# First expert block fed from on-chip rows by products with a table of ones, router products tile by tile

### Which function is being tuned?

```python
def _layer(x, cond, ...):
    h = _rmsnorm(x, p['g_pre_mix'][l]) * (1.0 + sc1) + sh1
    y, s_f, s_b = _mixer(h, s0_f, s0_b, n_seg, l, p)           # ends with @ w_out
    x = x + gt1 * _rmsnorm(y, p['g_post_mix'][l])
    h = _rmsnorm(x, p['g_pre_ffn'][l]) * (1.0 + sc2) + sh2
    y = _moe(h, l, p)
    return x + gt2 * _rmsnorm(y, p['g_post_ffn'][l]), s_f, s_b

def _moe(h, l, p):
    lg = t @ w_router_grp + b_router_grp          # 4 groups, the best one is taken
    le = t @ w_router_exp + b_router_exp          # 4 experts a group, the best two are taken
    ...                                           # softmaxes, gates
    for e in range(16):
        he = silu(t @ w_exp_gate[e]) * (t @ w_exp_up[e])       # 2048 -> 512
        out = out + gates[:, e:e + 1] * (he @ w_exp_down[e])   # 512 -> 2048
```

### What does the change do?

1. The router's 16 products over 384 tokens become three sets of 16 over 128 tokens, each behind the turns of its tile: turns of tiles 0 and 1, router of tile 0, turns of tile 2, router of tiles 1 and 2.
2. VectorE makes a table `r_here` (128 x 3 x 64) that has a one where a token goes to a row of block 0. TensorE multiplies columns of `h_tm` with it (16 sets of three products, `choose_rows`), which picks and turns the 64 rows in one step. The first gather and its turns go; the gathers begin with block 1.
3. The two weight loads that waited for the first gather wait for `choose_rows` instead.
4. VectorE applies the gate row to the last column block of tile 2 one tile earlier, and computes the pair weights behind `r_pair` rather than ahead of it. A count of blocks less one is put into `tab_i` for the last wait on the gathers.

```diff
+            def route(t):
+                wait_read(pe, "act", f"h2T{t}2")
+                wait_read(pe, "dve", f"h2T{t}3")
+                ...
+                toks = slice(t * P, (t + 1) * P)
+                for k in range(KT):
+                    j = k % 4
+                    m = mm(ps[32 * j:32 * j + 32, 5, toks], wr[:, k, :], hT[:, k, toks], start=(k < 4),
+                           stop=(k >= KT - 4), skip_group_check=True)
+            turn_h2(0)
+            turn_h2(1)
+            route(0)
+            turn_h2(2)
+            route(1)
+            route(2)
...
+            def choose_rows(i):
+                ...
+                for q in range(8):
+                    k = 8 * i + q
+                    for t in range(NT):
+                        m = mm(ps[:, 2 + i, q * BLK:(q + 1) * BLK], h_tm[:, t, k:D:KT], r_here[:, t, :], start=(t == 0),
+                               stop=(t == NT - 1), skip_group_check=True)
+                m.then_inc(S("x_turns"), 1)
+            pe.sem_inc(S("x_turns"), 1)
+            wait_read(pe, "act", "h223")
+            pe.wait_ge(S("first_rows"), 1)
+            choose_rows(0)
             pe.wait_ge(S("slots_ready"), 1)
             ...   # index products
+            choose_rows(1)
...
-            pe.wait_ge(S("x_gathered"), 16)
-            turn_rows()
...
             sp.wait_ge(S("h_stored"), 16 * NT)
-            sp.wait_ge(S("x_gathered"), 16)
+            sp.wait_ge(S("x_turns"), 3)
             load_weights(0, 5)
             load_weights(1, 0)
...
-            with pool.Fori(0, nblk) as b:
+            with pool.Fori(1, nblk) as b:
                 fetch(b)
...
+                if t == 1:
+                    weigh_rows(3, 2)
...
             step(ve.tensor_reduce(r_sl, r_one.rearrange("p r t e -> p (r t) e"), AX.X, ALU.add))
             for i in range(2 * NT):
+                v.op(ve.tensor_scalar(r_tok[:, i, :], pos_row, r_sl[:, i:i + 1], float(-BLK), ALU.subtract, ALU.is_equal))
+            v.sync()
+            v.op(ve.tensor_tensor(r_here, r_tok[:, 0:NT, :], r_tok[:, NT:2 * NT, :], ALU.add), S("first_rows"))
+            for i in range(2 * NT):
```

More of the change, by code:

```diff
@@ L168, in build @@
         wpair = sb("wpair", [P, 2, NT])
-        tab_i = sb("tab_i", [P, NE], I32)
+        tab_i = sb("tab_i", [P, NE + 1], I32)
         idx_i = sb("idx_i", [BLK, MAXB + 1], I32)
@@ L259, in build @@
         small(NT * EPG * NG)
+        r_here = small(NT, BLK)
         junk = region(25600, DV)
@@ L728, in _, with turn_h2 @@
                     out_half(nb, kh)
-            for t in range(NT):
+            def turn_h2(t):
                 pe.wait_ge(S("x2_scaled"), t + 1)
@@ L738, in _ @@
                     m.then_inc(filled(key), 1)
[L740 to L748, removed]
+            def route(t):
+                wait_read(pe, "act", f"h2T{t}2")
+                wait_read(pe, "dve", f"h2T{t}3")
+                if t == 0:
+                    pe.wait_ge(S("in_router"), 64)
+                    take(pe, 5, "routerT", ("act",))
+                toks = slice(t * P, (t + 1) * P)
[3 more added lines that the diff above has]
+                           stop=(k >= KT - 4), skip_group_check=True)
+                if t == NT - 1:
+                    m.then_inc(filled("routerT"), 1)
+            turn_h2(0)
[4 more added lines that the diff above has]
+            route(2)
             def turn_back(t):
@@ L787, in turn_rows @@
                     m.then_inc(S("x_turns"), 1)
+            def choose_rows(i):
+                last = used[2 + i][-1]
+                for r in uses[last][1]:
+                    wait_read(pe, r, last)
+                for q in range(8):
[8 more added lines that the diff above has]
+            choose_rows(0)
             pe.wait_ge(S("slots_ready"), 1)
@@ L795, in _ @@
             m.then_inc(filled("index"), 1)
-            wait_read(pe, "act", "h223")
+            choose_rows(1)
             pe.wait_ge(S("tables_ready"), 1)
@@ L803, in _ @@
                 pe.sem_inc(S(f"used{j}"), 1)
-            pe.sem_inc(S("x_turns"), 1)
-            pe.wait_ge(S("x_gathered"), 16)
-            turn_rows()
             def weights_in(e, j):
@@ L826, in expert_block @@
                                 m.then_inc(S(f"used{2 * kh + which}"), 1)
-                pe.wait_ge(S("x_gathered"), b * 16 + 32)
+                pe.wait_ge(S("x_gathered"), b * 16 + 16)
                 pe.nop(nofuse=True)
@@ L1060, in fetch @@
                 nc.gpsimd.tensor_copy(idx_now[:, :], idx_i[:, bass.ds(b, 1)]).then_inc(S("idx_in"), 1)
-                pool.wait_ge(S("idx_in"), b + 1)
+                pool.wait_ge(S("idx_in"), b)
                 pool.nop(nofuse=True)
@@ L1074, in gather_y @@
                                                 ).then_inc(S(f"y_gathered{t}{r}"), 16)
-            with pool.Fori(0, nblk) as b:
+            with pool.Fori(1, nblk) as b:
                 fetch(b)
             pool.wait_ge(S("in_gate"), 16 * NT)
-            pool.wait_ge(S("x_gathered"), nblk * 16)
+            stored = pool.value_load(tab_i[0:1, NE:NE + 1], min_val=NE - 1, max_val=MAXB - 1)
+            pool.wait_ge(S("x_gathered"), stored * 16)
             pool.nop(nofuse=True)
@@ L1734, in h_columns2, with weigh_rows @@
                                               ALU.mult, ALU.add), freed("dve", f"h2T{t}{g}") if i == 3 else None)
+            def weigh_rows(nb, t):
+                js = slice(nb * NCOL, (nb + 1) * NCOL)
+                b = read(dve, f"wo{nb}_{t}")
+                v.op(ve.tensor_tensor(y_sb[:, t, js], y_sb[:, t, js], ps[:, b, :], ALU.mult), freed("dve", f"wo{nb}_{t}"))
             def norm_tile(t):
@@ L1762, in _ @@
                     mod_row(5)
-                js = slice(nb * NCOL, (nb + 1) * NCOL)
                 for t in range(NT):
-                    b = read(dve, f"wo{nb}_{t}")
-                    v.op(ve.tensor_tensor(y_sb[:, t, js], y_sb[:, t, js], ps[:, b, :], ALU.mult), freed("dve", f"wo{nb}_{t}"))
+                    if (nb, t) != (3, 2):
+                        weigh_rows(nb, t)
                     if nb == 3:
@@ L1817, in _ @@
             first_largest(r_ex[:, 0], r_oh[:, 1], r_m2)
[L1819 to L1823, removed]
             for r in range(2):
@@ L1829, in _ @@
             step(ve.tensor_tensor(r_pair, r_one[:, 0], r_one[:, 1], ALU.add), S("pairs_ready"))
+            step(ve.tensor_tensor(r_t1, r_m2, r_top, ALU.add))
+            step(ve.reciprocal(r_t1, r_t1))
+            step(ve.tensor_tensor(r_pg, r_pg, r_t1, ALU.mult))
+            step(ve.tensor_tensor(wpair[:, 0, :], r_pg, r_top, ALU.mult))
+            step(ve.tensor_tensor(wpair[:, 1, :], r_pg, r_m2, ALU.mult))
             b = read(dve, "rank")
@@ L1853, in _ @@
                                       ALU.is_equal, ALU.mult), S("slots_ready") if i == 2 * NT - 1 else None)
-            v.op(ve.tensor_copy(tab_i[:, :], r_end), S("tables_ready"))
+            v.op(ve.tensor_scalar(tab_i[:, NE:NE + 1], r_end[:, NE - 1:NE], -1.0, None, ALU.add))
+            v.sync()
+            v.op(ve.tensor_copy(tab_i[:, 0:NE], r_end), S("tables_ready"))
             v.op(ve.tensor_copy(slot_i.rearrange("p r t -> p (r t)"), r_sl))
```

### What did one profiled run look like?

One profiled execution on the slowest core, in us unless ns is written; L12 is line 12 of the kernel. 1 busy time (PEld: TensorE's weight loads), 2 busy tenths in 40 slices (PEclk: granted clock), 3 DMA queues, 4 the chain that ended last, 5 costly groups with the idle time before them and its releaser, 6 DMA issues.

```text
span 1616.1 us, 13844 instructions
## 1 busy us (share of the span) xinstructions
PE 1395.9 (86%) x5196; PEld 645.6 (40%) x5196; DVE 743.7 (46%) x1245; ACT 239.1 (15%) x390; POOL 76.8 (5%) x127
## 2 busy tenths in 40 slices
PE   2678799999999979999999999589889988999881
PEld 0135354443555535555544444433333333333330
DVE  0136788988676578879793822500000000000005
ACT  1210220100011011211112001411101110111113
POOL 4000000000001000000000000000000000000001
PEclk9799899999999989999999999789998988999895
DMA  9995267767449542322227731999999999999985
GB/s 334 415 357 189 98 214 260 256 212 266 156 165 334 181 137 94 122 65 85 79 78 286 242 114 38 407 353 411 401 364 383 397 406 402 389 395 402 409 348 198
DMA packets 131198, 421.92 MB, mean 261 GB/s; under 512 B 8129, under 2 KB 73892, under 8 KB 113252
## 3 DMA queue, kind: packets, MB, share of 16 engines
q1 hardware_dynamic: 118100, 375.78, 61.4%
q0 software_dynamic: 6656, 32.61, 6.1%
q10 hardware_dynamic: 6384, 12.73, 2.2%
HBM read 409.53 MB, written 23.09 MB: 268 GB/s over the span
## 4 chain that ended last, share of the span: by engine, by line
PE 51%; DMA 24%; DVE 18%; issue 3%; ACT 3%; ACTq 0%; SPq 0%; POOLq 0%; DVEq 0%; POOL 0%
PE ps L494 14%; DMA s_mem<-in_w_exp_gate 12%; PE ps L823 11%; PE ps L497 10%; DMA s_mem<-in_w_ada 9%; DVE s_mem L1439 8%; PE ps L843 6%; DVE s_mem L1613 2%; PE ps L441 1%; PE ps L663 1%; DMA s_mem<-in_hy_freq 1%; DVE s_mem L1585 1%; PE ps L614 1%; PE ps L625 1%; PE ps L634 1%
## 5 line engine op out<-in xcount | busy, mean ns | idle before, releaser
L1439 DVE SCALAR_TENSOR_TENSOR s_mem<-s_mem,s_sT 128x512 f32<-128x512 f32 x480 | 339.4, 749 | 53.6 <-DMA s_mem<-in_w_ada 42.0
L494 PE MATMUL ps<-s_mem 128*128 128x384 f32 x1024 | 343.6, 493 | 1.1 <-DVE s_mem L1470 1.1
L497 PE MATMUL ps<-s_mem 128*128 128x512 f32 x768 | 336.1, 597 | 0.7 <-ACT s_mem L1256 0.7
L823 PE MATMUL ps<-s_mem 128*64 128x512 f32 x1152 | 263.6, 614 | 31.3 <-DMA s_mem<-in_w_exp_gate 30.7
L494 PEld LDWEIGHTS ps<-s_mem 128*128 128x128 f32 x1024 | 194.0, 192 | 142.0 <-issue 18.0
L497 PEld LDWEIGHTS ps<-s_mem 128*128 128x128 f32 x768 | 145.0, 191 | 182.0 <-issue 181.1
L823 PEld LDWEIGHTS ps<-s_mem 128*64 128x64 f32 x1152 | 89.6, 142 | 202.7 <-issue 201.8
L843 PE MATMUL ps<-s_mem 128*64 128x512 f32 x576 | 154.8, 699 | 9.3 <-DVE s_mem L1876 9.3
L1874 DVE TENSOR_TENSOR s_mem<-s_mem,ps 64x512 f32<-64x512 f32 x18 | 12.2, 680 | 324.1 <-ACT s_mem L1330 324.1
L843 PEld LDWEIGHTS ps<-s_mem 128*64 128x64 f32 x576 | 46.0, 159 | 105.0 <-issue 93.0
L1879 DVE COPY s_mem<-ps 128x512 f32<-128x512 f32 x18 | 12.4, 691 | 158.4 <-PE ps L843 158.4
(11 more groups left out here) (258 smaller groups left out, 938.9 us busy)
## 6 DMA issues: line engine op xcount, KB each, us to landing
s_mem<-in_w_ada SPq DMA_DIRECT2D x128, 512.0 KB, 4.8
s_mem<-in_w_exp_up SPq DMA_DIRECT2D x32, 2048.0 KB, 31.9
s_mem<-in_w_exp_gate SPq DMA_DIRECT2D x32, 2048.0 KB, 26.1
s_mem<-in_w_exp_down SPq DMA_DIRECT2D x32, 2048.0 KB, 30.5
s_mem<-in_w_in SPq DMA_DIRECT2D x24, 2048.0 KB, 9.1
s_mem<-in_w_ada SPq DMA_DIRECT2D x16, 2048.0 KB, 12.6
s_mem<-in_w_out SPq DMA_DIRECT2D x8, 2048.0 KB, 8.1
y_slots<-s_mem ACTq DMA_DIRECT2D x36, 256.0 KB, 11.1
```

What stands on the lines that cost most here:

```text
L494: m = mm(ps[:, banks[m_], 0:TOK], v[:, k, m_ * P:(m_ + 1) * P], hT[:, kk, :], start=(kk == 0), stop=(kk == KT - 1))
L497: m = mm(ps[:, banks[m_], :], hT[:, kk, m_ * P:(m_ + 1) * P], v[:, k, :], start=(kk == 0), stop=(kk == KT - 1))
L823: m = mm(ps[half, 0, :], hgT[:, kh * 8 + k, :], weights(e, 2 * kh + which)[:, k, :], start=(kh + k == 0), stop=(kh * 8 + k == KT - 1), ski ...
L1439: v.op(ve.scalar_tensor_tensor(out=o, in0=w, scalar=scale, in1=o, op0=ALU.mult, op1=ALU.add), S("piece_used") if last else None)
```

### How fast was the old version?

| | |
|---|---|
| median of 3 runs | 1617.66 us |
| profiled execution, its own time | 1617.95 us |
| its span | 1616.1 us |
| PE busy | 1395.9 us (86%) |
| DVE busy | 743.7 us (46%) |
| mean DMA rate | 261 GB/s |

### What was expected?

The weights' DMA stream was taken as the bound, with about 4 us lost; block 0 starting some 3 us earlier would move the end by 2 to 4 us, giving 1614.8 us, between 1610.8 and 1618.8.

### Faster or slower?

New time over old: 1.0043, so close to no change.

The changed kernel takes 1624.58 us (median of 7 runs, 1617.85 to 1632.07); the kernel before, in the same series, takes 1616.45 us (median of 7, 1614.82 to 1619.17). The ratio is 1.0043, with a 95% interval of 1.0026 to 1.006: some 7 us slower, where 1614.8 us was forecast. The profiled execution is the fastest of the seven (1617.85 us, span 1616.0 us). The weights' stream, the loads of the experts' weights that SyncE issues one behind the other, starts in it at 1003.46 us, in the trace of before at 1006.28, so times of the two traces are best counted from that start.

A forecast was written before the change was run, and what follows sets the result against it.

The forecast's parts named there:

- The weights' stream is the bound, and only its idle time counts.: From 1006 us on, DMA share about 1.0; the change counts only by wasted DMA time, about 4 us in all.
- The router by tiles and VectorE's order give some 4.5 us ahead of the rank products.: Router's last wait: 4.48 us become about 2; VectorE's earlier weighing saves about 1 more, the later pair weights 1.
- A picking instruction takes 0.126 us, 12 us in all.: Block 0's 48 float32 products, 96 instructions, priced like rank products: about 12 us, 6 ahead of index products, 6 behind.
- The loads go out at about 1053 us in place of 1054.86.: Two waiting weight loads go out at about 1053 us, not 1054.86; block 0 starts some 3 us earlier.
- The case of a slower kernel: Clock 0.50 from 1042 us: 0.17 us each, 96 take 16 us, loads 2 us later, end 1620 us; chance 0.07.
- The gather goes, and with it 4.79 us.: Ahead of block 0, the first gather of 4.79 us, its issue and its 16 turns go.

The follow-up runs named there:

- changed, second series: The changed kernel run once more with no edit, against the kernel before: 1623.33 us (5 runs), ratio 1.0031.

### Why was the prediction wrong?

The forecast was 1614.8 us, between 1610.8 and 1618.8; the changed kernel took 1624.58 us where the one before took 1616.45. The main cause of the measured slowdown is the length of the products that pick the rows of block 0. Their 96 instructions take 21.3 us (10.63 and 10.70), the two 2 MB weight loads that overwrite the rows must wait for them, and the weights' stream, which bounds this half of the kernel, has nothing to do for about 12 us. With the gather of block 0 put back alone the kernel took 1617.89 us where the one before took 1618.81 and the changed one 1623.33; with two thirds of the products left out, and every wait and gather where the change has them, it took 1611.72 where the one before took 1616.22.

The traces tell the same in one column. The stretch begins 40 us behind the first load of the expert weights and is 22 us long; its idle time is (1 - DMA share) x 22. Before and after:

```profile
1046.28:1068.28 22.00, 13.34 (x64) 5.68 (x65) 1.22 (x8) 1.19 (x2) 2.35 (x4) 0.66 0.87 328
1043.46:1065.46 22.00, 21.31 (x95) 16.84 (x96) 1.21 (x8) 1.19 (x2) 1.18 (x2) 0.53 0.46 180
```

The last column but one is the profiled execution's own length from that first load to its end.

| kernel | load goes out, us behind the stream's start | DMA share | idle, us | from the stream's start to the end, us | time against before (ratio) |
|---|---|---|---|---|---|
| before | 48.6 | 0.87 | 2.9 | 609.8 | 1 |
| changed | 55.4 | 0.46 | 11.9 | 612.5 | 1.0043 |
| changed, second series | 55.7 | 0.46 | 11.9 | 613.3 | 1.0031 |
| gather put back | 48.3 | 0.84 | 3.5 | 610.6 | 0.9994 |
| spare products ahead | 59.8 | 0.25 | 16.5 | 624.0 | 1.0085 |
| a third of the products | 40.9 | 1.01 | 0 | 602.9 | 0.996 |

0.1% is 1.6 us. 9.0 us more of idle time made the kernel 5 to 7 us slower, 13.6 us more 13.8 us slower, 2.9 us less 6.5 us faster: the order holds, the kernel with the gather put back being level with the one before within the noise, and the sizes within some 4 us. The profiled executions alone fit less well: their lengths from the stream's start differ from the 609.8 us of before by 2.7 and 3.5, 14.2 and -6.9 us. So the idle stretch gives the sign and the order of the times, and a part of their size stays open. A little of it is that the 40 us ahead of this stretch are used better after the change (share 0.98 and 0.99, before 0.96). There is idle DMA time further on too (before: share 0.71 from 1200 to 1210 us), which may take up a part of a delay or add to it; how much is open.

Point by point:

- **The weights' stream is the bound, and only its idle time counts.** Right in sign and order, as the table shows; in size only within some 4 us.
- **The router by tiles and VectorE's order give some 4.5 us ahead of the rank products.** Right, and a little low: 5.0 us, with the last tile's router products at 1.08 us where about 2 were put. The picking products began 32.4 us behind the stream's start (1035.89 - 1003.46), where some 34 was forecast.
- **A picking instruction takes 0.126 us, 12 us in all.** This is the step that failed: the term for the picking products was put at little more than half of what it is. An instruction takes 0.222 us, and all of them 21.3 us. The price was taken from the small products of the kernel before that count the ranks, which have weights of 128 x 128 too, but neighbouring ones, and which ran at a granted clock of 1.00 (the first of the two lines below). The picking products ran at 0.50, and take every sixteenth column. Each of the two differences alone is enough for the doubling, which is why removing one at a time changed nothing: every sixteenth column at a clock of 1.00 cost 0.20 to 0.22 us, neighbouring columns at 0.50 cost 0.218, and only neighbouring columns at 1.00 cost 0.107.
- **The loads go out at about 1053 us in place of 1054.86.** Wrong by that term: they go out at 1058.88 us, in a trace whose stream even began 2.8 us sooner. Counted from the stream's start that is 55.4 us where 46.7 was forecast, 8.7 us later: the 9.3 us that the products took beyond the forecast, less the 1.3 us by which they began sooner, and some 0.7 us between them. The start of block 0 moved with it, to 1059.47 us from 1057.53.
- **The case of a slower kernel: at the half clock an instruction takes 0.17 us, and the kernel ends at 1620 us.** It was held unlikely, and its mechanism was right: clock, late loads, starved stream. It was sized too small, since 0.17 was between the two levels where the load of weights in fact doubles. It should have been the likeliest case: the trace of before already showed a clock of 0.50 from 1042 us on (the second line).

```profile
1038.00:1039.00 1.00, 1.00 (x10) 1.00 (x10) 0.00 (x0) 0.00 (x0) 0.00 (x0) 1.00 0.96 401
1042.00:1046.00 4.00, 0.85 (x8) 0.85 (x9) 3.14 (x23) 0.00 (x0) 0.00 (x0) 0.50 0.98 414
```

- **The gather goes, and with it 4.79 us.** It went, but 21.3 us of products came in its place. Nor is its length fixed. With the router's part alone the gain would have been lost in it: the kernel with that part alone took 1617.89 us against 1618.81, for its gather, asked for 3.9 us sooner in the stream, took 8.4 us to land, and landed where it had before, 48.3 us behind the stream's start against 48.5.

On the stride, the Trainium skill, page "SBUF — State Buffer", section "Specifications (TRN2)", says that SBUF is read in lines of 16 bytes, that a line needs two hits for full bandwidth, and that each step to a new line is paid for. The weights here step by 64 bytes, a new line for every number. By that rule the products at the stride cost more than those on neighbouring columns, and at a granted clock of 1.00 the trace agrees (0.203 against 0.107 us); at 0.50 it shows next to no difference (0.222 against 0.218 us).

### What carries over to other kernels?

Price a small float32 matrix product by its weights' load, from a row that has the same number of weight columns, the same step between them and the same granted clock; the moving columns hardly mattered between 16 and 64. Where a stream of loads is the bound, list which loads wait for the memory that an operation reads: replacing a short DMA by more TensorE work is free only if it ends before the stream runs dry. And when a repair of one suspected cause changes nothing, test it with the other removed, before you drop it.

### What did the runs show of the hardware that was not expected?

- Float32 products with 128 weight columns and 16 to 64 moving ones took 0.217 to 0.228 us an instruction at the half clock, whatever the step or the source; at the full clock 0.107 us from neighbouring columns and 0.203 to 0.218 us from every sixteenth.
- In the changed kernel TensorE was busy without a break from 1035.89 to 1058.8 us, and the granted clock stayed at 0.50 all that time; it was at 0.96 in the stretch from 1064 to 1068 us, behind the start of block 0's products with 512 moving columns. With thirteen spare products of 512 moving columns ahead the clock was at 1.00 when the picking products began and fell to 0.50 some 4 us into them, with TensorE still busy.
- A gather of 64 rows of 8 KB landed in 4.79 us, and in 8.4 us when it was asked for 3.9 us sooner in the stream: both times 48.3 to 48.5 us behind the stream's start, 2 to 3 us after the loads ahead of it had let the DMA share fall below 0.6.
